# Writing the residual rows h in two halves, with one signal for each half, in a four-layer transformer kernel

## The edit

Each of the three places that write `h` now writes 512 columns, signals, and writes the other 512. In the `ple` step the multiplication ahead of the addition is split as well, so that the order is multiply, add, multiply, add. PE waits for one half ahead of each four transposes. The retention signal becomes a semaphore of its own, `ret_gated`. The output is stored in four transfers of 128 x 512 in place of two of 128 x 1024. Waits for a whole block wait for its second half.

```diff
+def rows_before(t):
+    return 2 * TB * sum(u not in (T_RET2, T_RET3) for u in range(T_FFN0, t))
+
+def rows_of(t, tb, half):
+    return rows_before(t) + 2 * tb + half + 1
...
             for tb in range(TB):
-                sp.wait_ge(rows_ready, rows_of(len(TURN_TILES)) + tb + 1)
-                sp.dma_start(out[tb * P:(tb + 1) * P, :], h[:, tb, :]).then_inc(stored, 16)
+                for half in range(2):
+                    cols = slice(half * BANK, (half + 1) * BANK)
+                    sp.wait_ge(rows_ready, rows_of(len(TURN_TILES), tb, half))
+                    sp.dma_start(out[tb * P:(tb + 1) * P, cols], h[:, tb, cols]).then_inc(stored, 16)
...
-                for b, bank, kts in turn_parts(t, tb):
+                for k, (b, bank, kts) in enumerate(turn_parts(t, tb)):
+                    if wait:
+                        pe.wait_ge(rows_ready, rows_of(t, tb, k))
                     for n, kt in enumerate(kts):
                         ins = nc.tensor.transpose(...)
...
-                pe.wait_ge(rows_ready, rows_of(t) + TB)
+                pe.wait_ge(ret_gated, TB * (n + 1))
...
                     if normed:
-                        act.wait_ge(rows_ready, rows_of(t) + tb + 1)
+                        act.wait_ge(rows_ready, rows_of(t, tb, 1))
                         h_squares(tb)
...
-                    v.scalar_tensor_tensor(h[:, tb, :], rows, rstd[:, 2 + tb:3 + tb], h[:, tb, :],
-                                           ALU.mult, ALU.add).then_inc(rows_ready, 1)
+                    for half in range(2):
+                        cols = slice(half * BANK, (half + 1) * BANK)
+                        v.scalar_tensor_tensor(h[:, tb, cols], rows[:, cols], rstd[:, 2 + tb:3 + tb], h[:, tb, cols],
+                                               ALU.mult, ALU.add).then_inc(rows_ready, 1)
...
-                    step(v.tensor_tensor(rows, rows, t1[:, tb, :], ALU.mult))
-                    v.tensor_tensor(h[:, tb, :], rows, h[:, tb, :], ALU.add).then_inc(rows_ready, 1)
+                    for half in range(2):
+                        cols = slice(half * BANK, (half + 1) * BANK)
+                        step(v.tensor_tensor(rows[:, cols], rows[:, cols], t1[:, tb, cols], ALU.mult))
+                        v.tensor_tensor(h[:, tb, cols], rows[:, cols], h[:, tb, cols], ALU.add).then_inc(rows_ready, 1)
...
-                    v.scalar_tensor_tensor(h[:, tb, :], rows, rstd[:, tb:tb + 1], gbuf[:, 1, :],
-                                           ALU.mult, ALU.add).then_inc(rows_ready, 1)
+                    for half in range(2):
+                        cols = slice(half * BANK, (half + 1) * BANK)
+                        v.scalar_tensor_tensor(h[:, tb, cols], rows[:, cols], rstd[:, tb:tb + 1], gbuf[:, 1, cols],
+                                               ALU.mult, ALU.add).then_inc(rows_ready, 1)
```

More of the change, by code:

```diff
@@ L127, in y_chunk @@
     return {"wo": lambda: C_WO[l] + PROJ_N, "out": lambda: C_OUT[l] + FFN_OUT_N, "proj": lambda: C_PROJ[l] + 1}[name]() - 1
-def rows_of(t):
-    return TB * (t - T_FFN0)
+def rows_before(t):
+    return 2 * TB * sum(u not in (T_RET2, T_RET3) for u in range(T_FFN0, t))
+def rows_of(t, tb, half):
+    return rows_before(t) + 2 * tb + half + 1
 def build(nc, x, pT, positions, inv_freq, gain_fm, gain_rows, onehot, rel_table, rel_table_2, causal, decay,
@@ L343, in build @@
         ret_summed = sem("ret_summed")
+        ret_gated = sem("ret_gated")
         ret_centered = sem("ret_centered")
@@ L401, in _ @@
             for tb in range(TB):
-                sp.wait_ge(rows_ready, rows_of(len(TURN_TILES)) + tb + 1)
-                sp.dma_start(out[tb * P:(tb + 1) * P, :], h[:, tb, :]).then_inc(stored, 16)
-            sp.wait_ge(stored, 16 * TB)
+                for half in range(2):
+                    cols = slice(half * BANK, (half + 1) * BANK)
+                    sp.wait_ge(rows_ready, rows_of(len(TURN_TILES), tb, half))
+                    sp.dma_start(out[tb * P:(tb + 1) * P, cols], h[:, tb, cols]).then_inc(stored, 16)
+            sp.wait_ge(stored, 16 * 2 * TB)
         @block.gpsimd
@@ L563, in turn_block, with turn_tiles @@
             def turn_block(t, tb, src=h):
-                pe.wait_ge(rows_ready, rows_of(t) + tb + 1)
-                turn_tiles(t, tb, src)
-            def turn_tiles(t, tb, src):
-                for b, bank, kts in turn_parts(t, tb):
+                turn_tiles(t, tb, src, True)
+            def turn_tiles(t, tb, src, wait=False):
+                for k, (b, bank, kts) in enumerate(turn_parts(t, tb)):
+                    if wait:
+                        pe.wait_ge(rows_ready, rows_of(t, tb, k))
                     for n, kt in enumerate(kts):
@@ L1078, in load_norm @@
             def load_norm(count):
-                act.wait_ge(rows_ready, rows_of((T_FFN2, T_MIX3, T_FFN3)[count - 1]) + TB)
+                act.wait_ge(rows_ready, rows_of((T_FFN2, T_MIX3, T_FFN3)[count - 1], TB - 1, 1))
                 for slot in range(2):
@@ L1310, in _ @@
                 c = C_MIX[l]
-                act.wait_ge(rows_ready, rows_of((T_MIX2, T_MIX3)[n]) + TB)
+                act.wait_ge(rows_ready, rows_of((T_MIX2, T_MIX3)[n], TB - 1, 1))
                 m_src = bias_tiles[NG * 16:, :, :].rearrange("h q k -> q h k")
@@ L1807, in _ @@
                 for tb in range(TB):
-                    v.tensor_tensor(t1[:, tb, 0:RW], o_rows[:, tb], ret[:, tb, 3 * RW:], ALU.mult).then_inc(rows_ready, 1)
+                    v.tensor_tensor(t1[:, tb, 0:RW], o_rows[:, tb], ret[:, tb, 3 * RW:], ALU.mult).then_inc(ret_gated, 1)
                 dve.wait_ge(m_hi, n + 1)
```

## The program it belongs to

```python
# first block, layers 0 and 1
h = h + rms_norm(y, g[1])                                  # y: the mixer's output
h = h + rms_norm(swiglu(rms_norm(h, g[2]), ffn_w_in[i], ffn_w_out[i]), g[3])
h = h + (p[i] @ ple_w_proj[i]) * jax.nn.sigmoid(h @ ple_w_gate[i])
# second block, two more layers
x = layer_norm(DN_ALPHA * x + hybrid_mixer(x, ...), ln1_g[l], ln1_b[l])
x = layer_norm(DN_ALPHA * x + conv_ffn(x, ...), ln2_g[l], ln2_b[l])
```

## Where the time went without the edit

| what | before |
|---|---|
| median of 3 runs | 1532.2 us (1531.04 to 1534.18) |
| the profiled execution: its time, its span | 1533.75 us, 1531.9 us |
| PE busy | 1475.2 us, 96% of the span |
| PEld, POOL, ACT, DVE busy | 1363.3, 1058.2, 676.5, 604.0 us |
| chain that ended last, by engine | PE 86%, DVE 8%, ACT 4%, DMA 1%, issue 1% |
| DVE writes of h at L1476, L1566, L1546 | 8, 8 and 4, each 128 x 1024 |

### Profiler output for the unedited kernel

One profiled execution on the slowest core, in us unless ns is written; L12 is line 12 of the kernel. 1 busy time (PEld: TensorE's weight loads), 2 busy tenths in 40 slices (PEclk: granted clock), 3 DMA queues, 4 the chain that ended last, 5 costly groups with the idle time before them and its releaser, 6 DMA issues.

```text
span 1531.9 us, 24247 instructions
## 1 busy us (share of the span) xinstructions
PE 1475.2 (96%) x10254; PEld 1363.3 (89%) x10254; DVE 604.0 (39%) x1270; ACT 676.5 (44%) x847; POOL 1058.2 (69%) x255
## 2 busy tenths in 40 slices
PE   6989999999999999989999999999999999999997
PEld 5878999888999999879998889889998899899985
DVE  5554433133223222244331335645440465544413
ACT  6576443335444444454433345434334246343430
POOL 4247888866565665568888668757888577678791
PEclk9999999999999999999999999999999999999998
DMA  6284655545555554435555465345556555355560
GB/s 226 81 298 167 210 189 173 193 164 190 173 174 183 165 180 157 165 112 205 193 172 194 165 245 203 104 146 181 186 176 221 185 209 199 111 190 173 188 220 28
DMA packets 63382, 271.72 MB, mean 177 GB/s; under 512 B 5978, under 2 KB 28688, under 8 KB 36273
## 3 DMA queue, kind: packets, MB, share of 16 engines
q1 hardware_dynamic: 38300, 242.62, 46.5%
q10 hardware_dynamic: 24981, 27.61, 5.3%
HBM read 269.08 MB, written 8.21 MB: 181 GB/s over the span
## 4 chain that ended last, share of the span: by engine, by line
PE 86%; DVE 8%; ACT 4%; DMA 1%; issue 1%; POOL 0%; SPq 0%; DVEq 0%; ACTq 0%
PE psum L420 82%; PE psum L572 1%; PE psum L791 1%; DVE psum L1465 1%; DVE h L1476 1%; ACT w_hi L983 1%; DVE newton L1412 1%; ACT xt_hi L1001 1%; DVE rstd L1415 1%; ACT prob L1171 1%; DVE prob L1639 0%; ACT lanes L1009 0%; DVE nmax L1641 0%; DMA gains<-gain_fm 0%; PE psum L497 0%
## 5 line engine op out<-in xcount | busy, mean ns | idle before, releaser
L412 POOL TENSOR_TENSOR w_lo<-raw,w_hi 128x2048 fp32r<-128x2048 f32 (+3 forms) x251 | 1058.0, 4232 | 441.6 <-ACT w_hi L983 440.9
L983 ACT ACTIVATE w_hi<-raw 128x2048 fp32r<-128x2048 f32 (+3 forms) x251 | 439.6, 1756 | 151.4 <-DMA raw<-w_tail 93.8
L420 PE MATMUL psum<-xt_hi,w_hi 128*128 128x256 f32 x1728 | 493.6, 286 | 7.1 <-DVE ht_lo L1525 6.3
L420 PE MATMUL psum<-xt_lo,w_hi 128*128 128x256 f32 x1728 | 490.3, 284 | 0.0
L420 PE MATMUL psum<-xt_hi,w_lo 128*128 128x256 f32 x1728 | 490.3, 284 | 0.0
L420 PEld LDWEIGHTS psum<-xt_hi,w_hi 128*128 128x128 f32 x1728 | 332.8, 193 | 13.9 <-DVE ht_lo L1525 6.8
L420 PEld LDWEIGHTS psum<-xt_lo,w_hi 128*128 128x128 f32 x1728 | 333.0, 193 | 0.1
L420 PEld LDWEIGHTS psum<-xt_hi,w_lo 128*128 128x128 f32 x1728 | 332.9, 193 | 0.0
L420 PE MATMUL psum<-w_hi,xt_hi 128*128 128x256 f32 (+3 forms) x664 | 215.7, 333 | 5.9 <-DVE xt_lo L1488 3.1
L420 PE MATMUL psum<-w_lo,xt_hi 128*128 128x256 f32 (+3 forms) x664 | 211.9, 327 | 0.0
L420 PE MATMUL psum<-w_hi,xt_lo 128*128 128x256 f32 (+3 forms) x664 | 211.8, 327 | 0.0
(11 more groups left out here) (207 smaller groups left out, 1408.1 us busy)
## 6 DMA issues: line engine op xcount, KB each, us to landing
raw<-w_tail SPq DMA_DIRECT2D x156, 1024.0 KB, 4.9
raw<-w_dil SPq DMA_DIRECT2D x24, 1024.0 KB, 4.9
raw<-w_mix SPq DMA_DIRECT2D x24, 1024.0 KB, 4.9
raw<-w_dil SPq DMA_DIRECT2D x16, 576.0 KB, 3.8
bias_tiles<-bias_rows ACTq DMA_DIRECT2D x1, 6912.0 KB
gbuf<-gain_rows ACTq DMA_DIRECT2D x12, 512.0 KB, 7.3
dbias<-bias_tiles ACTq DMA_DIRECT2D x16, 384.0 KB, 6.1
raw<-w_mla_a SPq DMA_DIRECT2D x3, 1024.0 KB, 7.9
```

The costliest lines, as they stand in the source:

```text
L412: nc.gpsimd.tensor_tensor(w_lo[:, s, 0:width], raw[:, s, 0:width], w_hi[:, s, 0:width].bitcast(F32), ALU.subtract).then_inc(lo_split, 1)
L420: return nc.tensor.matmul(dst, lhsT, rhs, start=start, stop=stop)
L983: nc.scalar.activation(w_hi[:, s, 0:width], raw[:, s, 0:width], ACT.Copy).then_inc(hi_split, 1)
```

## Measured

The edit hardly moved the run time (-0.37%).

| what | before | after |
|---|---|---|
| median of 17 runs each | 1532.6 us | 1526.0 us |
| ratio, with its 95% interval | | 0.9963 (0.9953 to 0.9974) |
| the profiled execution: its time, its span | 1533.75, 1531.9 us | 1526.04, 1524.2 us |
| PE busy | 1475.2 us | 1473.3 us, 97% of the span |
| DVE busy | 604.0 us | 608.0 us |

The medians are 6.6 us apart. The ratio agrees with the means of the runs, 1526.2 us and 1531.9 us, and times 1532.6 us it is 5.7 us less, with an interval of 4.0 to 7.2 us.

A forecast was written before the change was run, and what follows sets the result against it. The prediction took PE to bound the kernel, standing still for DVE's writes of h. Its terms summed to 5.2 us, about 5 us of it at the waits: 1532.2 - 5.2 = 1527.0 us, range 1524.5 to 1530.0 us.

The forecast's parts named there:

- PE bounds, and what it waits for at the borders counts: Ahead of the transposes PE stands still until DVE has written h: 13 waits, together 9.7 us; PE hardly waits for weights.
- The time won per wait: At 13 waits for h, four transposes run behind the first half: at most 0.5 us each, about 5 us in all.
- PE's wait for the low part of the turned rows: Behind the turns, three waits, 3.1 us: it comes up to 0.5 us sooner, but so does PE; nothing to 1 us.
- Turns at which PE is still at work give nothing: Seven of the twenty writes of h find PE still at work and give nothing.
- The way to a slower kernel: Waits ahead of the second four transposes break PE's stream by 0.2 us at twenty blocks: near 1534 us; slower, chance 0.03.
- The end: The last store starts slightly later but carries half the bytes: 0 to 0.3 us won.
- The sum: Over the whole kernel, 5.2 us less than 1532.2 us, so 1527.0 us.

## Review

### Why the prediction was right in direction and size, and which terms were off

**Main cause.** The changed kernel took 1526.0 us in place of 1532.6 us, ratio 0.9963 (0.9953 to 0.9974), because PE, which is busy 97% of the span, starts to turn (transpose) a block of rows of `h` as soon as DVE has written their first half. PE's waits for the rows fell from 9.7 us to 4.8 us. With half writes, half stores and all else kept but PE held until the second half, the kernel took 1531.4 us, where the kernel before took 1532.4 us beside it, ratio 1.0006 (0.9995 to 1.0017): nothing of the gain is left. With PE started behind the first half for the first 128 tokens only it took 1526.9 us (0.9973), for the other 128 only 1532.0 us (1.0001).

**PE bounds, and what it waits for at the borders counts.** Right: the times between two writes of `h`, with one turn in each, are 4.3 us shorter in all, and none of that came back later as a wait for weights: PE waited 2.8 us for POOL, which makes their low part, in both traces.

**The time won per wait: 0.5 us at most, 0.35 to 0.45 us on average, about 5 us in all.** The right order of size, but too high, and built from terms that were off: the thirteen turns gave 4.3 us, 0.33 us each. The prediction took a write of 512 columns as 0.62 us, read from the chain of waits, where a piece is cut at the start of the next, and the second half as 0.05 us later than the whole write. A half took 0.747 us and two of them 1.41 us against 1.284 us, so the second half is 0.13 us late. It took four transposes as 0.55 us, half of eight; four took 0.66 us. So the second four transposes end 0.84 us behind the end of the whole write, not 0.65 us, where the eight ended 1.15 us behind it before: 0.31 us, and 0.30 to 0.33 us is what five of the nine borders with a turn of the first 128 tokens (block 0) show. The Trainium skill ("Vector Engine (DVE) Microarchitecture Reference", 5.2) states a fixed cost of about 75 ns for each built-in instruction after overlap; the trace shows 0.13 us for the extra instruction here, which reads PSUM, so the kind of cost agrees and the measured size is larger.

**What made up for part of it.** At two borders the gain was 0.52 and 0.53 us, more than the transposes can give. There the copies of the turn (ACT, eight operations, 2.2 us) stand ahead of the squares that DVE's norm of block 1 waits for, so what counts is when the first copy starts. ACT before the change, 129 to 142 us:

```profile
133.83 2.17 ACT L1001 ACTIVATE xt_hi<-psum,gains 128x128 fp32r<-128x128 f32 x8 [5.16 <-PE psum L572]
...
136.88 0.64 ACT L1009 ACTIVATE lanes<-psum 128x512 bf16<-128x512 f32 x1
```

And with it:

```profile
133.29 2.18 ACT L1010 ACTIVATE xt_hi<-psum,gains 128x128 fp32r<-128x128 f32 x8 [4.63 <-PE psum L581]
...
136.34 0.64 ACT L1018 ACTIVATE lanes<-psum 128x512 bf16<-128x512 f32 x1
```

All of it is 0.54 us earlier, the lead of the first half: 0.80 us from the start of the write to the first transpose in place of 1.34 us. The prediction met this path only as PE's wait for the low part of the turned rows, and put it at nothing to 1 us. That wait fell from 3.1 to 2.7 us, the 0.2 us at each of the two borders by which they gave more than the others; that the same copies lead into DVE's next norm it did not count.

**The `ple` steps.** The prediction gave these steps, which multiply and then add, the same gain as the norms and did not look at the order multiply, add, multiply, add. They gave 0.18 to 0.19 us each from block 0 to block 1: two extra operations instead of one delay the second half. With the multiplication whole and only the addition by half they gave 0.36 to 0.37 us.

**Turns at which PE is still at work give nothing.** Right, though there are five such turns and not seven: behind the last two of the twenty writes comes no turn but the store. Behind the turns of the other 128 tokens (block 1) in the second pair of layers, three borders together changed by 0.03 us. Behind the second `ple` step the time to the next write was 113.81 us with PE started behind the first half and 113.78 us with PE held until the second.

**The way to a slower kernel: waits ahead of the second four transposes break PE's stream by 0.2 us at every block.** The break was there at the thirteen turns that PE waits for: eight transposes spread over up to 1.31 us instead of 1.09 us, and at two `ple` turns PE stood idle 0.64 and 0.68 us between the two groups. But it was paid out of the earlier start, and each of these turns still ended sooner after DVE's step began; at the other five nothing broke.

**The end: 0 to 0.3 us by the half stores.** Too low: 0.45 us, and 0.45 to 0.46 us in each of the kernels with half stores. The last store was issued 0.12 us later after the start of the last write, but the half stores took 2.0 to 2.1 us to land where the 128 x 1024 ones took 2.6 us.

**The sum.** Turns 4.3 us and end 0.45 us make 4.7 us, where the prediction had 5.2 us and the times have 5.7 us (4.0 to 7.2). The excess over 4.7 us is within the interval. The traced gain is smaller than forecast, and the median of 1526.0 us still lies beyond the forecast of 1527.0 us: that the two are so close is in part luck. Whether the change also makes a drop of TensorE's clock less likely, by shortening PE's waits, stays open: the profiled execution before had four drops in the middle, the one after two, but at the same work and after the same idle time one had dropped and the other not. In the six traces of this case none of the four waits of PE for `h` that lasted 1.7 to 1.8 us was followed by a drop.

### What to carry to other kernels

Where the bounding engine waits for a full tile and then works through it in parts, let the producer signal by part, and compute the gain from when the last part is ready plus one part's work, not from the first part's lead: an extra instruction makes the last part late (0.13 us here), and where two operations in a row are split it is twice that. Look also at the engine that copies behind the turn: where it leads into the next norm, the full lead of the first part is won. To judge a change of 0.3% when the clock moves the time by 0.25% either way, compare the times between the same events in two traces, and leave out the stretches at the low clock.

### What the runs showed of the hardware that was not expected

- TensorE drops to the lower of its two clock levels for a short time in the middle of a kernel in which it is busy 96% of the span, at places where it was idle shortly before. In the kernel before pairs of 512-column matmuls took 1.05 us instead of 0.62 us from 660 us on, after 1.87 us of idle time; in the changed kernel after the same 1.87 us they stayed at 0.62 us. Over the six traces of this case, the idle time of 1.87 us was followed by a drop in 3 of 6 times, those of 1.96 us in 4 of 12 and those of 3.15 us in 11 of 12. One such drop cost 1.6 us where two traces are otherwise alike (a border of 109.14 us instead of 107.51 us). The Trainium skill ("TensorE: Matmul & The Clock Gate", What's actually happening) states that the clock has a full and a half level and that the same kernel differs from run to run in how many matmuls run at the half one at its start; the traces agree on both levels, and here the middle of the kernel differs too, with 0.988 to 0.995 as the mean granted clock of 17 executions of one kernel.
- The start of the kernel moves as well: the first write of h began between 128.96 and 132.98 us in six executions whose instructions up to there do the same work.
- Eight transposes of 128 x 128 in a row took 1.09 us, in two groups of four 0.66 us each.
